# Square sums laid out for unstrided one-column products inside K's projection, and q's copy moved ahead of an exponential

**Profile.** How to read it: one execution, slowest core, us unless ns; L and a number is a source line. 1 busy time by engine, 2 the same in 40 slices (tenths; PEclk the granted TensorE clock), 3 DMA queues, 4 the chain that set the end, 5 groups by cost and what they waited for, 6 DMA issues and landing times.

```text
span 589.0 us, 8714 instructions; the slowest of 8 cores (580.3 to 589.0 us)
## 1 busy us (share of the span) xinstructions
PE 566.9 (96%) x2786; PEld 468.0 (79%) x2786; DVE 454.3 (77%) x624; ACT 345.5 (59%) x434; POOL 91.6 (16%) x99
## 2 busy tenths in 40 slices
PE   7999999899999999999999989999988799999996
PEld 4888888688888888888888878888876577888884
DVE  3789899587757676656688686879799987899883
ACT  3746354664737463542736663596598656877771
POOL 1011004751500210400400500041042000000000
PEclk9879999999999999999999999999999999999999
DMA  8962133915132011131336545337499999999970
GB/s 241 333 208 72 37 88 102 189 53 72 37 28 67 15 37 72 36 72 37 102 96 197 175 157 204 139 107 255 132 319 338 346 338 343 333 331 337 342 270 36
DMA packets 22158, 98.57 MB, mean 167 GB/s; under 512 B 2466, under 2 KB 2786, under 8 KB 16354
## 3 DMA queue, kind: packets, MB, share of 16 engines
q1 hardware_dynamic: 19730, 93.79, 48.2%
q10 hardware_dynamic: 2384, 4.23, 5.5%
HBM read 97.45 MB, written 0.56 MB: 166 GB/s over the span
## 4 chain that ended last, share of the span: by engine, by line
PE 83%; DVE 7%; issue 4%; POOL 3%; ACT 1%; DMA 1%; DVEq 0%; ACTq 0%; POOLq 0%; SPq 0%
PE ps L1389 12%; PE ps L1391 12%; PE ps L1390 12%; PE ps L1397 8%; PE ps L1398 8%; PE ps L1400 8%; PE ps L1428 3%; PE ps L1502 3%; DVE llo L1261 2%; PE ps L1516 2%; PE ps L1650 2%; PE ps L1518 2%; POOL tot L511 1%; PE ps L1548 1%; PE ps L1535 1%
## 5 line engine op out<-in xcount | busy, mean ns | idle before, releaser
L1389 PE MATMUL ps<-h_all,whi 128*128 128x512 f32 (+1 forms) x336 | 134.0, 399 | 1.9 <-DVE wlo L962 1.9
L1391 PE MATMUL ps<-h_all,wlo 128*128 128x512 f32 (+1 forms) x336 | 130.6, 389 | 0.0
L1390 PE MATMUL ps<-h_all,whi 128*128 128x512 f32 (+1 forms) x336 | 130.5, 388 | 0.0
L1261 DVE TENSOR_TENSOR llo<-lraw,lhi 128x2048 fp32r<-128x2048 f32 x45 | 103.0, 2331 | 9.0 <-ACT lhi L822 8.7
L981 DVE SCALAR_TENSOR_TENSOR cacc<-praw,cols_sb,cacc 128x1024 f32<-128x1024 f32 x76 | 100.8, 1326 | 9.7 <-ACT cacc L615 1.6
L962 DVE TENSOR_TENSOR wlo<-wraw,whi 128x1024 fp32r<-128x1024 f32 x72 | 90.4, 1294 | 14.4 <-ACT whi L550 14.0
L822 ACT CAST lhi<-lraw 128x2048 fp32r<-128x2048 f32 x45 | 84.3, 1910 | 8.8 <-DMA lraw<-wp 6.0
L550 ACT CAST whi<-wraw 128x1024 fp32r<-128x1024 f32 x72 | 73.8, 1047 | 21.2 <-DMA wraw<-wp 20.2
L1389 PEld LDWEIGHTS ps<-h_all,whi 128*128 128x128 f32 x336 | 63.5, 189 | 16.4 <-issue 4.5
L587 ACT COPY praw<-ps 128x512 f32<-128x512 f32 x40 | 23.3, 584 | 88.1 <-PE ps L1391 88.1
L1391 PEld LDWEIGHTS ps<-h_all,wlo 128*128 128x128 f32 x336 | 63.4, 189 | 12.9
(11 more groups left out here) (259 smaller groups left out, 959.3 us busy)
## 6 DMA issues: line engine op xcount, KB each, us to landing
lraw<-wp SPq DMA_DIRECT2D x45, 1024.0 KB, 13.8
wraw<-wp SPq DMA_DIRECT2D x76, 512.0 KB, 6.0
seg<-cum_d ACTq DMA_DIRECT2D x16, 256.0 KB, 6.3
xr<-xt SPq DMA_DIRECT2D x4, 640.0 KB, 16.4
xr<-xt SPq DMA_DIRECT2D x4, 384.0 KB, 6.0
post<-post SPq DMA_DIRECT2D x2, 512.0 KB, 11.4
x_res<-x_own SPq DMA_DIRECT2D x1, 512.0 KB, 15.2
out<-result SPq DMA_DIRECT2D x2, 256.0 KB, 2.1
```

The source lines that it names most:

```text
L1261: ve.tensor_tensor(llo[m % RAW2][:], lraw[m % RAW2][:], lhi[m % RING2][:].bitcast(F32), ALU.subtract).then_inc(S("l_lo_done"), 1)
L1389: te.matmul(dst, wh[:, w], cols_(h_hi, k), start=k == 0, stop=False, skip_group_check=True)
L1390: te.matmul(dst, wh[:, w], cols_(h_lo, k), start=False, stop=False, skip_group_check=True)
L1391: ins = te.matmul(dst, wl[:, w], cols_(h_hi, k), start=False, stop=k == KT - 1, skip_group_check=True)
```

**Starting point.**

| what | value |
|---|---|
| median of 3 runs | 591.38 us (589.92 to 606.22) |
| profiled execution | 590.5 us, span of its slowest core 589.0 us |
| spans of cores 0 to 7 | 582.6, 580.8, 589.0, 585.1, 586.4, 586.6, 580.3, 586.5 us |
| their mean granted clocks | 0.993, 0.995, 0.983, 0.985, 0.982, 0.988, 0.991, 0.991 |
| TensorE products busy | 566.9 us (96%) |
| VectorE busy | 454.3 us (77%) |
| ScalarE busy | 345.5 us (59%) |
| GpSimd busy | 91.6 us (16%) |
| chain that ended last | PE 83%, DVE 7%, issue 4%, POOL 3%, ACT 1%, DMA 1% |

**Computes.**

```python
def rmsnorm(x, w):
    xf = x.astype(jnp.float32)
    y = xf * lax.rsqrt(jnp.mean(xf * xf, axis=-1, keepdims=True) + EPS)
    return (y * w.astype(jnp.float32)).astype(x.dtype)
...
        h = rmsnorm(x, pre_mix_norm[i])
        proj = h @ w_in[i]
        z, xBC, dtf_raw, dtb_raw, q, k, v, gate_a, gate_b = _split_cols(proj, IN_SIZES)
        xBC = jax.nn.silu(depthwise_conv(xBC, conv_w[i], conv_b[i]))
...
        y = bidirectional_ssd(xs, dt_f, dt_b, A_f, A_b, Bm, Cm) + D_skip[i][:, None] * xs
...
        q = q.reshape(Bsz, L, ATTN_N_HEADS, ATTN_HEAD_DIM)
        mix = (jax.nn.sigmoid(gate_a) * y_ssd + jax.nn.sigmoid(gate_b) * y_attn) @ w_out[i]
...
        f = (jax.nn.silu(g) * u) @ w_ffn_out[i]
```

**Modification.** Square sums: the last addition of parts 2 and 3 of the first block, and of part 3 of the second, reads its two inputs in chunk order (with a stride) and writes a dense result for each chunk, so that TensorE's one-column products read a row of words without a stride. The five products of the second block are issued within K's second tile: two after its last step but one, three after its last step. ScalarE's squaring and VectorE's adding for the second block, and the second block's reciprocal and spreading operand, each move some places earlier. The opening warm-up has six products instead of seven. In the third tile, q's copy out of PSUM and the next weight's high part go ahead of the exponential of dt's weights.

```diff
@@ -69,6 +69,7 @@
     TILES += [("B", _g)] + [("x", 4 * _g + _j) for _j in range(4)]
 STEPS = len(TILES)
 C_BANK = (6, 7, 0, 1)
+SQ_LAST = ((0, XQ - 2), (0, XQ - 1), (1, XQ - 1))
 PAIRS = XT // 2
 
 
@@ -680,11 +681,11 @@
                 for k in range(4 * half, 4 * half + 4 - half):
                     hi(PIECE["q", k] + LEAD)
                 if half:
-                    dt_weight_exp()
                     act.wait_ge(S("piece_done"), PIECE["q", KT - 1] + 1)
                     sc.copy(halves(q_tok[:]), ps[:, 6:8, :]).then_inc(S("q_in"), 1)
+                    hi(PIECE["q", KT - 1] + LEAD)
+                    dt_weight_exp()
                     tile_silu(SUM_DT)
-                    hi(PIECE["q", KT - 1] + LEAD)
 
             def q_turned():
                 act.wait_ge(S("q_turned"), 1)
@@ -745,13 +746,13 @@
             for u in range(XQ):
                 h_high(u)
             hi(PIECE["k", 0])
+            square_x(XQ)
             c_move(0)
             c_move(1)
-            square_x(XQ)
             square_x(XQ + 1)
+            hi(PIECE["k", 1])
             c_move(2)
             c_move(3)
-            hi(PIECE["k", 1])
             square_x(XQ + 2)
             square_x(XQ + 3)
             k_move(0)
@@ -920,16 +921,17 @@
 
             def sum_squares(b, part):
 
-                total, new, last = sq[b][0], sq[b][part], b == 0 and part == XQ - 1
+                total, new = sq[b][0][:, 0, :], sq[b][part]
                 dve.wait_ge(S("x_squared"), b * XQ + part + 1)
-                if last:
-                    ve.tensor_tensor(new[:, 0, :], new[:, 0, :], new[:, 1, :], ALU.add).then_inc(S("sq_dve"), 1)
-                    return
-                if part:
+                if part and (b, part) != (0, XQ - 1):
                     dve.wait_ge(S("sq_dve"), sq_signals(b, part) - 2)
-                    ve.tensor_tensor(new[:, 0, :], new[:, 0, :], total[:, 0, :], ALU.add).then_inc(S("sq_dve"), 1)
+                    ve.tensor_tensor(new[:, 0, :], new[:, 0, :], total, ALU.add).then_inc(S("sq_dve"), 1)
                     dve.wait_ge(S("sq_dve"), sq_signals(b, part) - 1)
-                ve.tensor_tensor(total[:, 0, :], new[:, 0, :], new[:, 1, :], ALU.add).then_inc(S("sq_dve"), 1)
+                a, c, out = new[:, 0, :], new[:, 1, :], total
+                if (b, part) in SQ_LAST:
+                    a, c = (v.rearrange("p (l c) -> p c l", c=XPOS[b]) for v in (a, c))
+                    out = sq[b][1][:, SQ_LAST.index((b, part)) % 2, :].rearrange("p (c l) -> p c l", c=XPOS[b])
+                ve.tensor_tensor(out, a, c, ALU.add).then_inc(S("sq_dve"), 1)
 
             def spread_x(b):
 
@@ -1206,12 +1208,13 @@
             for part in range(XQ):
                 h_low(0, part)
             lo(PIECE["k", 0])
+            sum_squares(1, 0)
             lo(PIECE["k", 1])
-            for part in range(XQ):
+            for part in range(1, XQ):
                 sum_squares(1, part)
             lo(PIECE["v", 0])
+            spread_x(1)
             lo(PIECE["v", 1])
-            spread_x(1)
             dve.wait_ge(S("wdt_hi"), 1)
             ve.tensor_tensor(whl[:, :, HH:2 * HH], wdt[:], whl[:, :, 0:HH].bitcast(F32), ALU.subtract).then_inc(S("wdt_lo"), 1)
             h_part(1, 0)
@@ -1430,13 +1433,19 @@
 
             def rms_sum(b):
 
-                for src, first, n in (((sq[0][0], True, sq_signals(0, XQ - 2)), (sq[0][XQ - 1], False, sq_signals(0, XQ - 1))),
-                                      ((sq[1][0], True, sq_signals(1, XQ - 1)),))[b]:
-                    pe.wait_ge(S("sq_dve"), n)
-                    for c in range(XPOS[b]):
-                        ins = te.matmul(ps[:, 2, c:c + 1], src[:, 0, c:c + (P - 1) * XPOS[b] + 1:XPOS[b]], ones[:, 0:1],
-                                        start=first and c == 0, stop=True, skip_group_check=True)
-                ins.then_inc(S("rms_summed"), 1)
+                for part in (XQ - 2, XQ - 1):
+                    if (b, part) in SQ_LAST:
+                        rms_part(b, part, range(XPOS[b]))
+
+            def rms_part(b, part, chunks):
+
+                i = SQ_LAST.index((b, part))
+                pe.wait_ge(S("sq_dve"), sq_signals(b, part))
+                for c in chunks:
+                    ins = te.matmul(ps[:, 2, c:c + 1], sq[b][1][:, i % 2, chunk_cols(c)], ones[:, 0:1],
+                                    start=i != 1 and c == 0, stop=True, skip_group_check=True)
+                if part == XQ - 1 and chunks[-1] == XPOS[b] - 1:
+                    ins.then_inc(S("rms_summed"), 1)
 
             def rms_spread(b):
 
@@ -1556,7 +1565,14 @@
                 if t == 0:
                     h_ready(0, XQ - 1)
                 ready(n)
-                by_weights(ps[:, 6 + t, 0:3 * CHUNK], n, lambda h, k: h[:, k, 0:3 * CHUNK]).then_inc(S("piece_done"), 1)
+                for k in range(KT):
+                    ins = by_weights(ps[:, 6 + t, 0:3 * CHUNK], n, lambda h, k: h[:, k, 0:3 * CHUNK], (k,))
+                    if t and k == KT - 1:
+                        ins.then_inc(S("piece_done"), 1)
+                    if t and k >= KT - 2:
+                        rms_part(1, XQ - 1, (range(2), range(2, XPOS[1]))[k - KT + 2])
+                if t == 0:
+                    ins.then_inc(S("piece_done"), 1)
                 held[6 + t] = ("kv_moved", t + 1)
 
             def v_rows():
@@ -1684,7 +1700,7 @@
                     {"turn_o": turn_o, "q": q_rows, "score": score, "turn_p": turn_p, "pv": pv}[tag[0]](*tag[1:])
 
             pe.wait_ge(S("const_step"), 6)
-            keep_warm(7, 7)
+            keep_warm(7, 6)
             pe.wait_ge(S("side_landed"), 16)
             side_col = [nc.s_assert_within(pe.value_load(side[0:1, n:n + 1]), 0, 256,
                                            skip_runtime_bounds_check_because="the host writes 0 or 256, by the core's position alone")
@@ -1697,7 +1713,6 @@
                 c_tiles(gs)
             k_tile(0)
             k_tile(1)
-            rms_sum(1)
             v_rows()
             pe.wait_ge(S("wdt_lo"), 1)
             dt_blocks()
```

**Effect.** Slower: a run takes 0.55% more time than it did.

| | before | after |
|---|---|---|
| median of 9 runs | 589.92 us (588.97 to 606.22) | 593.37 us (591.63 to 605.68) |
| profiled execution, span of its slowest core | 590.5 us, 589.0 us (core 2) | 592.55 us, 591.0 us (core 3) |
| spans of cores 0 to 7 | 582.6, 580.8, 589.0, 585.1, 586.4, 586.6, 580.3, 586.5 | 586.6, 589.9, 590.6, 591.0, 586.2, 589.9, 586.0, 590.9 |

The ratio is 1.0055, 95% interval 1.0037 to 1.0074: the changed kernel is slower by about half a per cent, 3.5 us by the medians. The median of before is 1.5 us lower than in the table ahead of the prediction because six more runs came with those of after. Two of the nine runs of each kernel were slow ones (604 to 606 us; in the changed kernel's one die had a lower clock), and the ratio leaves them out.

A forecast was written before the change was run, and what follows sets the result against it. The prediction took TensorE, busy for 96% of the span, to bound the kernel. Gains at the start, in the square sums, the clock and q summed to 8.6 us for the slowest core; other cores gain less, so 584 us, range 579 to 590.

The forecast's parts named there:

- the term for q: Third tile: copy ahead of the exponential; of 4.0 us lost (2.28 waiting, 1.7 low clock), 3.2 us remain as gain.
- The forecast's own way to a slower kernel: One-column products inside K still lower the clock, VectorE's strided reads delay the sums, TensorE waits: 592 us; slower, chance 0.02.
- Unstrided products: Second block's five one-column products fall from 2.34 to 1.1 us, first block's six save 0.6: 1.8 us in all.
- The clock from 37 to 44 us: Granted clock of 0.53 there cost 3.3 us; if TensorE no longer pauses, 2 us counted as coming back.
- The wait for VectorE's last sum: TensorE's 0.8 us wait before the second block's five products goes; only half counted, 0.4 us, as V's low part comes late.
- One warm-up product fewer: At the start, seven warm-up products take 9.06 us and VectorE's last square sum ends before them; one fewer gives about 1.2 us.
- q's copy itself: Copy moved ahead of the exponential removes TensorE's 2.28 us wait and the low clock after it: 3.2 us of gain.

**Why the prediction was wrong.**

**The outcome.** The forecast was 584 us, range 579 to 590, where the kernel before stood at 591.38 us by its first three runs. Over nine runs of each, measured were 593.37 us against 589.92, slower by 0.55% (0.37 to 0.74%).

**The main cause.** The change puts three things ahead of the exponential of dt's weights on ScalarE: q's wait for its last product, q's copy, and the high part of a weight four pieces on. That weight was asked for at 101.75 us, right behind TensorE's products that its issue waited for, and its transfer took 12.3 us in the profiled run (the median over the kernel is 6.0). The change did not slow the transfers: those asked for from 96 to 120 us took 13.0 us in the median on core 2 of the kernel before and 12.6 on core 3 of the changed one, but before, the exponential stood ahead of that high part. ScalarE stood 5.4 to 8.6 us for it on all eight cores. The exponential, GpSimd's weights that need it and VectorE's reads of the turned tile came that much later, TensorE waited 3.1 to 6.6 us at the next turn, and the granted clock fell behind the wait (0.66 to 0.93 from 124 to 130 us, where it had been 1.00 on every core). With that one high part put back behind the exponential and the SiLU, q's copy left where the change put it, the kernel took 613.73 us beside the changed kernel's 617.05 on the same chip. TensorE did not wait at that turn on any core. q's part of the change alone took 619.56 us beside 616.16 for the kernel before. That chip held four of the eight cores below the full clock in this stage; on the other four the high part put back was worth 6.3 us (592.1 against 598.4).

**The step that failed.** It was the term for q: of 4.0 us lost at q's copy (2.3 us of waiting and 1.7 us of low clock) 3.2 us were to remain as gain, since VectorE was to wait for the weights until 117.3 us as before and only a little waiting was to return. Instead q's part alone cost 3.4 us (619.56 against 616.16). The term took the time of the weights `wsel` as fixed. It was not: ScalarE makes the exponential for it, ScalarE works strictly in its order, and what the change put ahead could wait on a transfer. VectorE's first read came at 120.9 us on core 3, and 119.6 to 124.5 us is where the turn after q's began on the eight cores, against 117.2 to 122.9 before. The diff showed the high part's new place, and the forecast spoke only of the copy's. The forecast's own way to a slower kernel, 592 us by square sums that come late, lies near the measured time, but by another mechanism: the square sums' part was a gain.

The Trainium skill, "PSUM — Partial Sum Buffer", section "Engine vs sequencer instructions", says that ScalarE's queue is strict FIFO. The trace agrees: the table load of the exponential starts at 115.26 us, right behind the high part that began at 114.19, though its input `ddif` was ready by about 108 us.

**How the end came out.** Before, q was turned at 110.8 to 114.9 us on the eight cores, after at 110.0 to 111.4: by the latest core of each kernel 3.5 us had been gained. The turn after q's began on the latest core at 124.5 instead of 122.9 us, so 5.1 us were lost between the two turns. The last turn of the projections began there at 430.9 instead of 428.1 us, 1.1 us more lost. The low clock behind the wait explains that in size: 0.80 over the 7.5 us from 124.5 us on that core is 1.5 us. The time is 3.5 us longer by the medians. Cores that had lost nothing before now lose too: cores 1 and 6 went from 580.8 and 580.3 us to 589.9 and 586.0.

**What was right, and its sizes.** The square sums' part is a gain, smaller than the 5.4 us counted for it in all. Alone it took 616.15 us beside 620.98 for the kernel before, on a chip with 0.81 of the clock in that stage; on another chip it was worth 2.5 us, as the difference of the changed kernel and q's part alone.
- Unstrided products: the forecast had the five at 1.1 us instead of 2.34, measured are 1.3 (0.26 each instead of 0.47, where 0.22 was counted, read from products of 64 columns). A weight load of the five fell from 0.31 to 0.19 us, one of the first block's from 0.26 to 0.19.
- The clock from 37 to 44 us: 2 of 3.3 us were counted. It came back fully on cores 2 to 7, where 0.53 to 0.76 became 1.00; core 0 went from 0.76 to 0.82, and core 1 had 1.00 before.
- The wait for VectorE's last sum: 0.4 us were counted as gain. It is still there, 0.64 to 2.0 us on seven of eight cores (0.3 to 0.8 on all eight before). The addition that reads with a stride of five words took 1.40 us instead of 0.82, and x's parts also landed after ScalarE was ready for them (0.55 and 0.89 us of waiting).
- One warm-up product fewer: 1.2 us were counted. Three cores started the first products 0.7 to 1.3 us earlier, five 0.2 to 0.7 us later. Core 3 waited 1.30 us for VectorE, whose sum stood behind a part of x that ScalarE had waited 1.16 us for, and started at 12.82 instead of 12.22 us. The forecast read core 2, where VectorE's last sum was done 1.2 us ahead of the first products; on core 3 of the kernel before it was done at 12.11 us, only 0.1 us ahead. There the warm-up had covered a transfer, and this term was too large.
- q's copy itself: 3.2 us of gain were counted for it. With the high part behind the exponential, q's copy first took 616.59 us and q's copy in its old place 616.15, at 0.81 of the clock. On the other chip the kernel with the copy first was 2.4 us under the kernel before, no more than the sums' part's 2.5. So no gain of the copy in the end time is shown. At the turn after q's it is: on the four cores of that chip at full clock in this stage it began at 116.2 to 117.7 us with the copy first and at 118.6 to 121.1 with the copy in its old place. What that is worth with all eight cores at full clock was not measured.

The Trainium skill, "SBUF — State Buffer", section "Door 1: The DMA port swizzle", says that SBUF has 16-byte lines and that reads which leave their line at each access pay, four float32 being the free distance. The five-word stride agrees (0.82 to 1.40 us on VectorE). The three-word stride was not free here either: 0.56 to 0.69 us, so the measurement decides for that one.

**What to carry to other kernels.**

When a diff moves an instruction forward on an engine that works in order, list everything that now stands ahead of each later instruction, and for each the latest thing that it waits for; a transfer that was hidden behind other work becomes the start of all that follows. Here the copy ahead of the exponential did no harm, and the one cast behind it, which nobody needed soon, turned a gain into a loss. And where engines pass work round in a ring (ScalarE, GpSimd, VectorE, TensorE), don't hold one engine's arrival fixed while the order on another changes.

**What the runs showed of the hardware.**

- A transfer of 512 KB landed in 6.0 us in the median over the kernel, and 12.3 us after it was asked for where it ran beside two broadcast loads of the cumulative sums; in the same stretch of the kernel before the median was 13.0 us. From 107 to 110 us of the changed kernel's core 3 the DMA engines were 0.83 busy at 72 GB/s, from 16 to 25 us 1.00 busy at 329 GB/s. That the broadcast loads are what held the weight was not tried.
- TensorE's wait of 5 us was followed by some 5 us at half the clock (core 3 of the changed kernel, 122.5 to 127.9 us): eight transposes took 1.94 instead of 1.03 us.
- Chips differ. Two chips held the clock at 0.81 to 0.94 for long stretches on some or all cores, and the medians of all kernels lay at 613 to 622 us there. The new wait was shorter where the clock was lower (in one run of the changed kernel 3.5 to 4.7 us on cores 4 to 7, 2.1 to 3.8 us on cores 0 to 3, whose clock was lower), and the same change cost 3.5 us on one chip and 0.9 us, within the spread of the runs, on another.
